# Weighted sums of 28 weight halves: from TensorE matmuls to VectorE multiply-adds, with a column of ones on TensorE for the sum over partitions

**Profiler page.** How to read it: one execution, slowest core, us unless ns; L and a number is a source line. 1 busy time by engine, 2 the same in 40 slices (tenths; PEclk the granted TensorE clock), 3 DMA queues, 4 the chain that set the end, 5 groups by cost and what they waited for, 6 DMA issues and landing times.

```text
span 1623.9 us, 22489 instructions
## 1 busy us (share of the span) xinstructions
PE 1440.2 (89%) x9813; PEld 745.6 (46%) x9813; DVE 653.5 (40%) x1005; ACT 316.7 (20%) x529; POOL 76.2 (5%) x201
## 2 busy tenths in 40 slices
PE   5999999957887797899999949999998789999992
PEld 2445555526776544433333334555653353333331
DVE  1114344145667315423332335475733543332234
ACT  2221211133333103000000033432112300000002
POOL 7000000000000000000000020000000000000002
PEclk9999999977989798999999979999999899999997
DMA  9686675020000106999997861111100699999894
GB/s 359 218 298 206 211 237 176 1 104 3 3 2 10 47 0 261 360 428 378 348 426 293 340 247 52 52 52 53 52 0 1 246 372 402 386 339 423 331 350 168
DMA packets 88143, 334.17 MB, mean 206 GB/s; under 512 B 6521, under 2 KB 37485, under 8 KB 70637
## 3 DMA queue, kind: packets, MB, share of 16 engines
q1 hardware_dynamic: 74336, 290.04, 46.8%
q10 hardware_dynamic: 7948, 21.72, 3.4%
q0 software_dynamic: 5760, 20.97, 3.4%
HBM read 309.65 MB, written 23.07 MB: 205 GB/s over the span
## 4 chain that ended last, share of the span: by engine, by line
PE 76%; DVE 12%; DMA 6%; ACT 4%; issue 2%; POOL 0%; SPq 0%; DVEq 0%; ACTq 0%; POOLq 0%
PE banks L1784 18%; PE banks L1331 16%; PE banks L1806 10%; PE banks L1704 5%; DVE work L1920 4%; PE banks L1372 4%; PE banks L1320 3%; PE banks L1247 2%; DMA work<-in_w_down_dram 2%; PE banks L1688 2%; DMA work<-h_rows,idx_tok 1%; DVE work L1926 1%; PE banks L1767 1%; DMA ring<-in_w_ada_dram 1%; DVE work L2249 1%
## 5 line engine op out<-in xcount | busy, mean ns | idle before, releaser
L1331 PE MATMUL banks<-h_features,ring 128*128 128x512 f32 (+1 forms) x656 | 292.8, 601 | 5.6 <-ACT h_features L915 4.0
L1784 PE MATMUL banks<-ring,work 128*64 128x512 f32 x672 | 232.6, 602 | 2.3 <-issue 2.3
L1784 PE MATMUL banks<-work 128*64 128x512 f32 x512 | 212.2, 595 | 0.0
L1331 PEld LDWEIGHTS banks<-h_features,ring 128*128 128x128 f32 (+1 forms) x656 | 122.0, 190 | 158.9 <-issue 155.1
L1920 DVE TENSOR_TENSOR work<-work,banks 128x256 f32<-128x256 f32 (+2 forms) x88 | 47.7, 565 | 194.1 <-PE banks L1784 144.7
L1806 PE MATMUL banks<-work 128*64 128x512 f32 x320 | 112.7, 593 | 0.0
L1920 DVE TENSOR_TENSOR work<-work 128x512 f32<-128x512 f32 (+9 forms) x202 | 100.2, 496 | 14.1 <-ACT work L1110 3.6
L1784 PEld LDWEIGHTS banks<-ring,work 128*64 128x64 f32 x672 | 72.4, 138 | 68.6 <-issue 63.9
L1806 PE MATMUL banks<-ring,work 128*64 128x512 f32 x256 | 98.4, 592 | 0.0
L1784 PE MATMUL banks<-h_features,work 128*64 128x512 f32 x192 | 90.8, 621 | 2.2 <-ACT work L1172 2.2
L1704 PE MATMUL banks<-y_features,ring 128*128 128x512 f32 x192 | 85.4, 607 | 6.4 <-DVE small L2449 6.4
(11 more groups left out here) (367 smaller groups left out, 1824.5 us busy)
## 6 DMA issues: line engine op xcount, KB each, us to landing
ring<-in_w_up_dram SPq DMA_DIRECT2D x16, 2048.0 KB, 13.3
y_features<-in_w_ada_dram SPq DMA_DIRECT2D x28, 1024.0 KB, 5.9
work<-in_w_down_dram SPq DMA_DIRECT2D x14, 2048.0 KB, 13.4
ring<-in_w_gate_dram SPq DMA_DIRECT2D x12, 2048.0 KB, 12.2
work<-in_w_up_dram SPq DMA_DIRECT2D x10, 2048.0 KB, 13.3
work<-in_w_gate_dram SPq DMA_DIRECT2D x10, 2048.0 KB, 13.3
h_features<-in_w_gate_dram SPq DMA_DIRECT2D x8, 2048.0 KB, 8.9
ring<-in_w_down_dram SPq DMA_DIRECT2D x8, 2048.0 KB, 12.2
```

The lines of the kernel that those rows point to most:

```text
L1331: ins = mm(PS[0:w, b, :], lhsT=W[:, k, c0:c0 + w], rhs=h[:, k, :], start=(k == 0), stop=(k == KD - 1))
L1784: ins = mm(PS[rows, bank, :], lhsT=xt[:, k, rows], rhs=ws[lane][:, k, :], start=(k == 0), stop=(k == KD - 1))
```

**Timings so far.**

| what | value |
|---|---|
| TensorE busy | 1440.2 us (89%) |
| VectorE busy | 653.5 us (40%) |
| ACT busy | 316.7 us (20%) |
| 120 to 280 us: TensorE, VectorE busy | 157.0 us, 65.6 us |
| granted clock there, DMA share | 1.00, 0.57 to 0.76 |
| matmuls of the halves: records, busy | 448, 30.8 us |
| ACT copy of a block to be shifted, mean | 687 ns |
| VectorE operation behind it, median | 750 ns |

**Reference program.**

```python
cond = jax.nn.silu(c)                                   # (1, 1024)
for l in range(DEPTH):                                  # 2 layers
    mod = cond @ w_ada[l] + b_ada[l]                    # (1, 6144)
    sh_m, sc_m, g_m, sh_f, sc_f, g_f = [m[:, None, :] for m in jnp.split(mod, 6, axis=-1)]
    h = rms_norm(x, norm_gain[l, 0]) * (1.0 + sc_m) + sh_m
    ...                                                 # h @ w_in, the two head groups
    x = x + g_m * (jnp.concatenate([y_first, y_second], axis=-1) @ w_out[l])
    h = rms_norm(x, norm_gain[l, 1]) * (1.0 + sc_f) + sh_f
    x = x + g_f * grouped_moe(h, w_router, router_bias, w_gate[l], w_up[l], w_down[l])
```

**Patch.** The sums of the 28 halves move from TensorE to VectorE: `sum_halves` multiplies the first row block by its column of `cond` and adds the other seven one after another (each waits for the one before), into one of four rows of 256 that are used in turn. TensorE's turn of a half then takes this row with a column of ones in place of `quarter_ends`. The ACT copies of the halves fall away; the pieces stay as they were. A half's place is loaded again once VectorE has summed it. The wait for `final_gain` counts on another semaphore.

```diff
+        SUMMED_ON_PE = [unit for unit in UNITS if unit[0] != "half"]
...
+        half_sum = [acc[:, 1, 0:256], acc[:, 1, 256:512], ST.rearrange("p a b -> p (a b)"), work[:, 20736:20992]]
...
             def load_half(i):
-                sp.wait_ge(sem("unit_summed"), unit_done("half", i - 2) if i >= 2 else unit_done("first", 0))
+                if i < 2:
+                    sp.wait_ge(sem("unit_summed"), unit_done("first", 0))
+                else:
+                    sp.wait_ge(sem("half_summed"), i - 1)
...
             def copy_units(n, i):
 
                 for unit in units_at(n, i):
-                    u = UNITS.index(unit)
+                    if unit[0] == "half":
+                        continue
+                    u = SUMMED_ON_PE.index(unit)
                     act.wait_ge(sem("unit_summed"), unit_done(*unit))
...
             def ada_turn(unit):
 
-                u = UNITS.index(unit)
-                if u < FIRST_UNITS:
-                    pe.wait_ge(sem("first_units_copied"), u + 1)
+                what, i = unit
+                if what == "half":
+                    pe.wait_ge(sem("half_summed"), i + 1)
+                    row, ends = half_sum[i % 4], ones[:, 0:1]
                 else:
+                    u = SUMMED_ON_PE.index(unit)
                     pe.wait_ge(sem("unit_copied"), u - FIRST_UNITS + 1)
+                    row, ends = unit_row(u), quarter_ends
                 for j in range(unit_width(unit) // P):
                     c = unit_column(unit) + j
-                    ins = mm(PS[:, 7, c:c + 1], lhsT=unit_row(u)[:, j * P:(j + 1) * P], rhs=quarter_ends,
-                             start=True, stop=True)
+                    ins = mm(PS[:, 7, c:c + 1], lhsT=row[:, j * P:(j + 1) * P], rhs=ends, start=True, stop=True)
                 ins.then_inc(sem("unit_turned"), 1)
...
+            def units(turning, new):
+
+                for unit in turning:
+                    ada_turn(unit)
+                for unit in new:
+                    if unit[0] != "half":
+                        ada_sums(unit)
+                return new
...
                     signal(ins, "proj_copied")
...
+                    if l == 0:
+                        sum_halves(n, 0)
...
                     for step in steps_after(l, n):
                         attention(l, step)
+                    if l == 0:
+                        sum_halves(n, 1)
+
+            def sum_halves(n, i):
+
+                for what, half in units_at(n, i):
+                    if what == "half":
+                        w, total = half_place[half % 2], half_sum[half % 4]
+                        dve.wait_ge(sem(f"half_loaded{half % 2}"), half_arrivals(half))
+                        if half >= 4:
+                            dve.wait_ge(sem("unit_turned"), unit_turned("half", half - 4))
+                        ins = tsc(total, w[:, 0, :], cond[:, 0:1], ALU.mult)
+                        for k in range(1, KD):
+                            link(ins)
+                            ins = stt(total, w[:, k, :], cond[:, k:k + 1], total, ALU.mult, ALU.add)
+                        signal(ins, "half_summed")
```

**Outcome.** The edit cost 2.7% of the run time.

The changed kernel took 1665.42 us, the median of four runs (1658.66 to 1671.99), against 1623.87 us before: ratio 1.0267, 95% interval 1.0238 to 1.0297. The profiled execution has a span of 1661.7 us. It is slower, as forecast, but by 41.5 us where 17 were forecast.

The account below looks back on a forecast made before the run. TensorE was taken to pace the first layer's projections, waiting in order for VectorE's sums. Blocks without score step +15, block 7's decay sums +4, score blocks +2, four early halves -4: about +17, 1641 us, 8 in 10 between 1622 and 1662.

Parts of the forecast that it names:

- in a block without a score step nothing covers the first sum: Blocks 7, 8, 11, 15, 19: TensorE waits about 5 us against 2.1 saved, a loss near 3 each, +15 us.
- the block with the decay sums: Block 7 of the first layer's projections: decay sums push its second sum past the next projection, +4 us.
- the eight blocks with a score step: First layer: VectorE needs about 14.7 us per two-half block against 13.5 before; the eight together lose +2 us.
- 30 saved: First layer's projections: the change takes 1.07 us per half off TensorE, 28 times, 30 us on the path.
- The first step that failed: VectorE's sums: eight dependent 256-element operations at 0.42 us, with gaps about 3.5 us per half, 98 us in all.
- The second step that failed: First layer's projections on TensorE: 7.13 us each, with almost no gap before the change.
- The other side: VectorE's sums end inside score steps and projections, TensorE hardly waits; about 1600 us; faster by over 0.2% had 0.13.

**Why the forecast had the side right and the size wrong.**

In this part "the stage" is the stretch up to the first transposes behind projection block 19, where the modulation halves are done: they start at 286.1 us before and at 328.8 us after, 42.7 us later.

**The main cause.** The kernel became slower, as forecast and for the reason that the forecast gave: TensorE works in program order, and the change made its turns wait for VectorE sums that had only just begun. In the trace TensorE stood still for 49.2 us at these turns, and the matmuls that it no longer ran had kept it busy for 30.8 us. With each turn (of halves and pieces) moved one place later in TensorE's program, and no work added or left out, the kernel took 1630.9 us against 1623.9 before (ratio 1.0038, interval 1.0013 to 1.0063), where the change as made took 1665.4 us (1.0267, interval 1.0238 to 1.0297): some 35 of the 41.5 us hang on the place of the turn.

**The waits were counted nearly right, in part by luck.** The forecast said that in a block without a score step nothing covers the first sum, so that TensorE waits about 5 us there, in five blocks. Measured were 4.55, 4.16, 4.15, 4.22 and 5.32 us. It said 4 us for the block with the decay sums; measured 4.50 us. For the eight blocks with a score step it said a loss of 2 us in all; their waits came to 22.2 us against some 15 us saved (14 halves at 1.07 us), so about 7. In all it had about 47 us of waits (17 lost and 30 saved), and 49.2 were measured. That they agree so well is luck in part: the sums were dearer than forecast, which lengthens the waits, and slow projections covered some of it; with matmuls put into the waits so that projections were fast, matmuls and waits together made 63.1 us.

**The first step that failed: the price of a VectorE operation.** The forecast took 0.42 us from a row of a two-tensor operation on 256 elements. The multiply-add takes its factor from a column, one value per partition, and measured 0.485 us; the first multiply 0.354. That made a sum 4.0 us and not 3.5. The rows of before had it: on 511 elements out of PSUM such a multiply-add took 750 ns, a two-tensor operation on 512 took 688. With one of the eight row blocks left out, which gives a sum of 3.5 us, the stage was 10.7 us shorter. For a float32 `tensor_tensor` add the Trainium skill (VectorE: DVE Perf Modes, section "The TRN2 errata") states (N + 151) / 0.96 ns, by which 256 elements take an estimated 424 ns; the trace's 420 ns for the two-tensor operation agrees, and for the multiply-add with a column the measured 485 ns decides.

**The second step that failed: projections at their old speed.** The forecast kept 7.13 us throughout. Before the change TensorE ran without a gap to speak of from 120 to 280 us and the granted clock was 1.00, its higher level of 2.4 GHz. After it, with a wait of 4.55 us, one of 4.50 and one of 4.16 between 119.8 and 143.5 us, the mean fell to 0.79 from 120 to 160 us, a mixture with the lower level of 1.2 GHz. Eight projections took 8.7 to 10.2 us and two score steps 6.4 and 5.5 us in place of 3.8, 22 us more than at full clock; 3 us of this are block 7's, which stands ahead of the first long wait. The Trainium skill (TensorE: Matmul & The Clock Gate, section "HAM oscillation") says that idle time between bursts of matmuls brings the lower clock back; the trace agrees for the seven slow projections behind waits (0.79 against 1.00), and block 7 is open.

**But the clock is worth less than its rows say.** Added up along TensorE, the miss looks like the clock: 49.2 us of waits less 30 us saved make 19, near the forecast's 17, and 22 us of slow work bring that to 41 of 42.7. The runs contradict this. With matmuls put into the waits, nearly all projections took 7.1 us again, and yet the stage was only 7.3 us shorter (0.8 us of it ahead of the first added matmul) and the kernel took 1661.1 us (1657.9 to 1662.1), not distinguishable from 1665.4 (1658.7 to 1672.0). Added matmuls and remaining waits made 63.1 us where 49.2 us of waits had been; some 3 us of the 63.1 are added matmuls that outlasted the sum. In a block with a score step VectorE merges, forms products and only then sums: behind a projection of 7.11 us TensorE still waited 2.96 us there. What TensorE wins in such a block it spends waiting. A slow projection is in part time that would have been waited anyway.

**The sum of the miss.** Of 42.7 us in the stage the forecast had 17. The price of the sum is worth 10.7 us (one row block left out) and the speed of the projections 9.7 us besides (the same with matmuls in the waits; 7.3 with the full sums). Of the 9.7 us, 5.6 came behind the first added matmul; 4.1 came ahead of it, where block 7 happened to be fast. With both terms near what the forecast assumed, 22.3 us were measured. Up to 3.6 us of these are matmuls that ran on behind the shorter sum, so 2 to 5 us of waiting were missed besides; the eight blocks with a score step, which lost 7 us in place of 2, are the likely place. All these figures are differences of single profiled executions, so the split between price and speed is rough.

**The other side, that VectorE hides the sums and most of 30 us stays.** It could not have come by the place of the turns alone. With turns that waited for no sum at all TensorE reached the end of the stage at 285.5 us against 286.1 before: no loss, but no gain either, though 30.8 us of matmuls were gone. VectorE was busy for 147 of the 160 us from 120 to 280 us, and TensorE waited 27.3 us for the attention's operands, which VectorE prepares.

What stays open: with turns one place later, six waits of 27.7 us are left. Whether a still later turn would remove them was not tried; the run without waits suggests that, with VectorE's work in its present order, about the time of before is the most that could come of it. Another order of VectorE's work was not tried.

**What to carry to other kernels.**

Work moved from a full engine to one that is under half busy is not free if the full engine still waits for it in its own order: look where the result is taken up, and put that place so far behind that the producer has had its time, here one place for 35 us. Add up what the receiving engine then has in the busiest stretch, not over the whole kernel; here 65.6 us of VectorE work in 160 us became 115.5, and 147 once no turn waited, and then VectorE set the pace. Idle time that stands behind another engine is not won back by making the waiting engine's own work faster: 22 us of slow work gave 7.3 us in the stage. And take the price of an operation from a row with the same operands, a factor per partition included.

**What the runs showed of the hardware.**

- A factor read from a column (one value per partition) costs VectorE about 60 ns per operation: 485 against 420 to 427 ns for a plain two-tensor operation at 256 float32 elements in SBUF, 750 against 688 ns at 511 and 512 out of PSUM. The form of the operation is not what costs it: on 512 elements an operation of the same form (two tensors and a factor) took 752 ns with a column and 691 to 692 ns with a constant (changed kernel, outside the stage).
- A multiply of 256 float32 elements by such a column took 354 ns, the multiply-add with a second tensor 485 ns.
- Projection block 7 took 10.18 us after the change without a long wait ahead of it, 7.83 before; ahead of it stand a projection with 16 columns, sums with 32 columns and matmuls with 16 rows. It was the one projection longer than 7.13 us in this stretch before the change too. With the added matmuls it took 8.81 us, with seven row blocks and the matmuls 7.11; what sets it is open.
- In the code behind the stage, the same in all kernels, 895.1 to 903.7 us were measured from the transposes of layer 0 to those of layer 1: a gain or loss of some us in one stage need not show in the kernel's time.
